# Hybrid decoder layer on one core: the attention stretch with 64-row score tiles, half-width value products, one bias operation a head, sums scaled by Pool, and z tiles ahead of B and C

### What does this kernel compute?

```python
def sliding_window_attention(q, k, v, sinks):
    ...
    scores = jnp.einsum('bnqkgd,bnskd->bnkgqs', qb, kk).astype(jnp.float32) * (HEAD_DIM ** -0.5)
    ...
    bias = -slopes[:, :, None, None] * dist.astype(jnp.float32)[None, None]
    scores = jnp.where(mask[None, :, None, None], scores + bias, -jnp.inf)
    sink = sinks.astype(jnp.float32).reshape(ATTN_KV_HEADS, grp)[:, :, None, None]
    m = jnp.maximum(jnp.max(scores, axis=-1, keepdims=True), sink)
    p = jnp.exp(scores - m)
    probs = p / (jnp.sum(p, axis=-1, keepdims=True) + jnp.exp(sink - m))
    out = jnp.einsum('bnkgqs,bnskd->bnqkgd', probs.astype(v.dtype), vv)

def mamba2_mixer(z, xbc, dt_raw, conv_w, conv_b, dt_bias, a_log, d_skip, norm_w):
    xbc = jax.nn.silu(causal_dwconv(xbc, conv_w) + conv_b)
    ...
    y = ssd_chunked(xs, dt, a_heads, bm, cm) + xs * d_skip[:, None]
    y = y.reshape(bsz, seq, D_INNER) * jax.nn.silu(z)
    # RMS norm within each of the 4 groups, then the product with w_ssm_o
```

### What was edited?

Six things change together. The scores of the two heads of a pair are two products, each over 64 rows of the array, in banks 4 and 5, where before one zero-padded operand gave both heads. The value products write 64 columns a head, in place of 128 of which half were left unread. The bias is added by one operation a head, over 384 columns. The division by the sums moves from VectorE (four operations) to Pool (two). Turned probabilities go to banks 6 and 7 instead of 5 and 6, the value stage and the sums come in the middle of a tile, and ScalarE makes the high part of the next tile ahead of the exponentials. The z tiles come ahead of their x tiles, the first ahead of B and C, with a third z buffer; the Mamba stages of a group hang on its x tile plus two; the early half of the decay stage comes one tile sooner.

```diff
            ("B", 0, "w_in", 0, C_B, 2), ("C", 0, "w_in", 0, C_C, 2)]
-    out += x(0) + x(1) + x(2) + so(0) + [x(3)[0]] + so(1) + [x(3)[1]] + so(2)
+    out = out[:3] + [x(0)[1]] + out[3:] + [x(0)[0], x(1)[1], x(1)[0], x(2)[1], x(2)[0]] + so(0)
+    out += [x(3)[1], x(3)[0]] + so(1) + so(2)
...
 
-    put(3, "decay", 0)
     q0 = LAST_TILE["q", 0]
+    put(LAST_TILE["kvdt", 0] + 1, "rates", 0)
+    put(q0 + 1, "decay", 0)
     for hp in range(HQ // 2):
-        put(q0 + hp + 4, "pv", hp)
         put(q0 + hp + 3, "pt", hp)
-        put(q0 + hp + 2, "probs", hp)
         put(q0 + hp + 1, "scores", hp)
-    put(LAST_TILE["C", 0] + 2, "cb", 0)
+    put(q0 + HQ // 2 + 3, "cb", 0)
     for g in range(SG):
-        z = LAST_TILE["z", g]
+        z = LAST_TILE["x", g] + 2
...
 
-ORDER = ["decay", "pv", "pt", "probs", "scores", "cb", "norm", "y", "xt", "state", "decays",
+
+def middle_stages():
+
+    at = {}
+    q0 = LAST_TILE["q", 0]
+    for hp in range(HQ // 2):
+        at.setdefault(q0 + hp + 4, []).append(("pv", hp))
+        at.setdefault(q0 + hp + 2, []).append(("probs", hp))
+    return at
+
+
+MIDDLE = middle_stages()
+
+ORDER = ["rates", "decay", "pt", "scores", "cb", "norm", "y", "xt", "state", "decays",
...
         ssd0 = cur[0] - arena
-        zt = [put(f"zt{i}", [P, TK, T]) for i in range(2)]
+        zt = [put(f"zt{i}", [P, TK, T]) for i in range(3)]
...
         btok = put("btok", [P, SG, NS])
-        v2 = put("v2", [P, NT, HKV, P])
-        kpad = put("kpad", [P, HKV, 2, T])
+        vv = put("vv", [P, NT, HKV, HD])
+        kk2 = put("kk2", [P, HKV, T])
...
         qt = put("qt", [P, KD, T])
-        dist = put("dist", [P, 2 * P])
+        dist = put("dist", [P, 3 * P])
...
         ysq = put("ysq", [P, TK, T])
-        rs = put("rs", [P, T])
+        rs = place("rs", [P, T], at=tmp_at)
...
             def stage(what, arg):
-                if what == "decay":
+                if what in ("rates", "probs"):
+                    pass
+                elif what == "decay":
...
                     use.claim(4)
-                    mm(bank[4][:, :], qt[:, hp, P:T], kpad[:, g, :, :], start=True, stop=True
-                       ).then_inc(S("bank4_full"), 1)
                     use.claim(5)
-                    mm(bank[5][:, 0:T], qt[:, hp, 0:P], kpad[:, g, :, 0:P], start=True, stop=True
-                       ).then_inc(S("bank5_full"), 1)
+                    halves_of = [slice(HD * hd, HD * hd + HD) for hd in range(2)]
+                    for hd, r in enumerate(halves_of):
+                        mm(bank[4 + hd][:, 0:T], qt[r, hp, P:T], kk2[r, g, :], start=True, stop=True,
+                           skip_group_check=True)
+                    for hd, r in enumerate(halves_of):
+                        mm(bank[4 + hd][:, T:T + P], qt[r, hp, 0:P], kk2[r, g, 0:P], start=False, stop=True,
+                           skip_group_check=True).then_inc(S(f"bank{4 + hd}_full"), 1)
...
                     hp, = arg
-                    pe.wait_ge(S("probs_made"), hp + 1)
+                    pe.wait_ge(S("probs_made"), 2 * (hp + 1))
...
                     res.then_inc(S("bank6_full"), 1)
-                    use.claim(5)
+                    use.claim(7)
                     for hd in range(2):
-                        res = tr(bank[5][:, T + hd * P:T + (hd + 1) * P], sc[hp % 2][:, hd, T:T + P], ident[:, :])
-                    res.then_inc(S("bank5_full"), 1)
-                    use.next(5, 6)
-                    moved["pt", hp] = [(5, use.n[5]), (6, use.n[6])]
+                        res = tr(bank[7][:, hd * P:(hd + 1) * P], sc[hp % 2][:, hd, T:T + P], ident[:, :])
+                    res.then_inc(S("bank7_full"), 1)
+                    use.next(6, 7)
+                    moved["pt", hp] = [(6, use.n[6]), (7, use.n[7])]
...
                     use.claim(7)
-                    o = bank[7][:, :].rearrange("p (h t) -> p h t", h=2)
-                    mm(o[:, :, P:T], v2[:, 0, g, :], pt[:, :, 0, :], start=True, stop=False, skip_group_check=True)
-                    mm(o[:, :, P:T], v2[:, 1, g, :], pt[:, :, 1, :], start=False, stop=True, skip_group_check=True)
-                    mm(o[:, :, 0:P], v2[:, 0, g, :], pt[:, :, 2, :], start=False, stop=True, skip_group_check=True
-                       ).then_inc(S("bank7_full"), 1)
+                    for kc, part, cols in ((0, 0, slice(T + P, 2 * T)), (1, 1, slice(T + P, 2 * T)),
+                                           (0, 2, slice(T, T + P))):
+                        for hd in range(2):
+                            res = mm(bank[7][HD * hd:HD * hd + HD, cols], vv[:, kc, g, :], pt[:, hd, part, :],
+                                     start=part == 0, stop=part > 0, skip_group_check=True)
+                    res.then_inc(S("bank7_full"), 1)
...
                     for m in range(TK):
+                        if m == TK // 2:
+                            for what, *rest in MIDDLE.get(t, []):
+                                stage(what, rest)
...
             def stage(what, arg):
-                if what == "decay":
+                if what == "rates":
...
                     A_(tmp32[:, 3, :], tmp32[:, 2, :], ACT.Ln).then_inc(S("dt_ln"), 1)
+                elif what == "decay":
...
                        ).then_inc(S("bank6_free"), 1)
-                    use.full(5)
-                    A_(pt[:, :, 2, :], bank[5][:, T:2 * T].rearrange("p (h t) -> p h t", h=2), ACT.Copy
-                       ).then_inc(S("bank5_free"), 1)
-                    use.next(5, 6)
+                    use.full(7)
+                    A_(pt[:, :, 2, :], bank[7][:, 0:T].rearrange("p (h t) -> p h t", h=2), ACT.Copy
+                       ).then_inc(S("bank7_free"), 1)
+                    use.next(6, 7)
...
                     use.full(7)
-                    for hd in range(2):
-                        r = slice(64 * hd, 64 * hd + 64)
-                        res = A_(xtb[r, 0, hp, :], bank[7][r, hd * T:(hd + 1) * T], ACT.Copy)
-                    res.then_inc(S("attn_hi"), 1)
+                    A_(xtb[:, 0, hp, :], bank[7][:, T:2 * T], ACT.Copy).then_inc(S("attn_hi"), 1)
...
             for t in range(TD):
-                act.wait_ge(S("pe_tiles"), t + 1)
...
                     silu_next = None
+                for what, *rest in MIDDLE.get(t, []):
+                    stage(what, rest)
+                act.wait_ge(S("pe_tiles"), t + 1)
...
                     elif kind == "z":
-                        if arg >= 2:
-                            act.wait_ge(S("yz_made"), arg - 1)
+                        if arg >= 3:
+                            act.wait_ge(S("yz_made"), arg - 2)
                         for i in range(2):
-                            res = A_(zt[arg % 2][:, 2 * i:2 * i + 2, :], pair[i], ACT.Silu)
+                            res = A_(zt[arg % 3][:, 2 * i:2 * i + 2, :], pair[i], ACT.Silu)
...
                         res.then_inc(freed, 1)
-                for what, *rest in stages_after(t):
+                now = stages_after(t)
+                turn = 1 + max([i for i, s in enumerate(now) if s[0] == "pt"], default=-1)
+                if not any(s[0] == "scores" for s in now):
+                    turn = len(now)
+                for what, *rest in now[:turn]:
...
                 split_dense(t + HL)
+                for what, *rest in now[turn:]:
+                    stage(what, rest)
...
             def stage(what, arg):
-                if what == "decay":
+                if what == "rates":
...
                     res.then_inc(S("a_made"), 1)
+                elif what == "decay":
...
                     if hp >= 2:
-                        dve.wait_ge(S("bank5_full"), pt_full[hp - 2])
-                    use.full(4)
-                    use.full(5)
+                        dve.wait_ge(S("bank7_full"), pt_full[hp - 2])
                     for hd in range(2):
-                        head = 2 * hp + hd
-                        ch.done(V.scalar_tensor_tensor(sc[par][:, hd, 0:T], dist[:, :], SLOPE[head],
-                                                       bank[4][:, hd * T:(hd + 1) * T], ALU.mult, ALU.add)) \
-                            if hd == 0 else \
-                            V.scalar_tensor_tensor(sc[par][:, hd, 0:T], dist[:, :], SLOPE[head],
-                                                   bank[4][:, hd * T:(hd + 1) * T], ALU.mult, ALU.add
-                                                   ).then_inc(S("bank4_free"), 1)
-                    for hd in range(2):
-                        head = 2 * hp + hd
-                        res = V.scalar_tensor_tensor(sc[par][:, hd, T:T + P], dist[:, P:2 * P], SLOPE[head],
-                                                     bank[5][:, hd * P:(hd + 1) * P], ALU.mult, ALU.add)
-                        if hd == 0:
-                            ch.done(res)
-                    res.then_inc(S("bank5_free"), 1)
+                        use.full(4 + hd)
```

(69 more changed lines are left out.)

### What does the profiler show before the change?

One profiled execution on the slowest core, in us unless ns is written; L12 is line 12 of the kernel. 1 busy time (PEld: TensorE's weight loads), 2 busy tenths in 40 slices (PEclk: granted clock), 3 DMA queues, 4 the chain that ended last, 5 costly groups with the idle time before them and its releaser, 6 DMA issues.

```text
span 1512.0 us, 19529 instructions
## 1 busy us (share of the span) xinstructions
PE 1423.5 (94%) x7759; PEld 849.0 (56%) x7759; DVE 552.2 (37%) x1006; ACT 373.0 (25%) x556; POOL 64.2 (4%) x116
## 2 busy tenths in 40 slices
PE   6788978889999998999999999999999999999996
PEld 6777877777788875444444444444444444444442
DVE  5577556666666433221222212212212212212212
ACT  5466455545545432000000001001001000000101
POOL 2000000001013000000000000000000000000000
PEclk9899989999999998999999999999999999999998
DMA  6322333244476476999999999999999999999994
GB/s 206 102 94 84 95 101 104 91 137 170 170 249 248 162 310 285 404 428 429 427 427 430 428 427 428 429 428 427 428 429 429 427 429 429 428 427 429 428 427 198
DMA packets 65453, 477.36 MB, mean 316 GB/s; under 512 B 5665, under 2 KB 6817, under 8 KB 40705
## 3 DMA queue, kind: packets, MB, share of 16 engines
q1 hardware_dynamic: 64560, 473.74, 76.8%
q0 software_dynamic: 848, 3.02, 0.6%
HBM read 475.68 MB, written 1.05 MB: 315 GB/s over the span
## 4 chain that ended last, share of the span: by engine, by line
PE 76%; DVE 3%; ACT 2%; issue 1%; DMA 1%; POOL 0%; DVEq 0%; ACTq 0%
PE bank L784 30%; PE bank L794 15%; PE bank L480 12%; PE bank L808 8%; PE bank L856 5%; PE bank L836 1%; PE bank L818 1%; DVE w_lo L1255 1%; PE bank L587 1%; ACT w_hi L912 1%; DMA raw<-in_w_gate 1%; PE bank L660 0%; PE bank L827 0%; PE bank L638 0%; DMA raw<-in_w_ssm_o 0%
## 5 line engine op out<-in xcount | busy, mean ns | idle before, releaser
L784 PE MATMUL bank<-ring,xe 128*64 128x512 f32 x2048 | 448.4, 596 | 0.8 <-DVE xe L1767 0.8
L784 PEld LDWEIGHTS bank<-ring,xe 128*64 128x64 f32 x2048 | 144.6, 137 | 299.5 <-issue 298.5
L794 PE MATMUL bank<-ring,ae 128*64 128x512 f32 x1024 | 225.3, 592 | 0.0
L1255 DVE TENSOR_TENSOR w_lo<-raw,w_hi 128x2048 fp32r<-128x2048 f32 (+1 forms) x66 | 152.7, 2320 | 92.0 <-ACT w_hi L912 91.9
L480 PE MATMUL bank<-xta,w_hi 128*128 128x256 f32 x912 | 180.2, 298 | 0.2 <-issue 0.2
L1761 DVE TENSOR_TENSOR h<-bank,h 128x512 f32<-128x512 f32 x128 | 82.5, 686 | 255.6 <-PE bank L856 255.6
L1749 DVE TENSOR_SCALAR gg<-bank 128x512 f32<-128x512 f32 x32 | 22.1, 692 | 378.4 <-PE bank L784 378.4
L794 PEld LDWEIGHTS bank<-ring,ae 128*64 128x64 f32 x1024 | 73.4, 137 | 146.5 <-issue 145.8
L480 PEld LDWEIGHTS bank<-xta,w_hi 128*128 128x128 f32 x912 | 152.1, 203 | 1.1 <-issue 0.6
L808 PEld LDWEIGHTS bank<-sel,u 128*128 128x128 f32 x1024 | 126.1, 200 | 23.9 <-issue 22.7
L1196 ACT ACTIVATE gs<-gg 128x512 f32<-128x512 f32 x32 | 20.2, 630 | 462.4 <-DVE gg L1749 462.4
(11 more groups left out here) (294 smaller groups left out, 1323.2 us busy)
## 6 DMA issues: line engine op xcount, KB each, us to landing
ring<-in_w_gu SPq DMA_DIRECT2D x128, 2048.0 KB, 23.5
ring<-in_w_dn SPq DMA_DIRECT2D x64, 2048.0 KB, 22.7
raw<-in_w_in SPq DMA_DIRECT2D x24, 1024.0 KB, 5.0
raw<-in_w_ssm_o SPq DMA_DIRECT2D x8, 1024.0 KB, 5.2
raw<-in_w_gate SPq DMA_DIRECT2D x8, 1024.0 KB, 5.2
raw<-in_w_ckv SPq DMA_DIRECT2D x8, 1024.0 KB, 5.9
raw<-in_w_attn_o SPq DMA_DIRECT2D x4, 1024.0 KB, 5.0
raw<-in_w_out SPq DMA_DIRECT2D x4, 1024.0 KB, 5.3
```

Of the source, the lines that this page charges most:

```text
L784: res = mm(bank[b][SLOTS * n:SLOTS * n + SLOTS, :], xe[:, 2 * k + kk, :], w[:, at:at + TN], start=False, stop=k == GU_TILES - 1 and kk == ...
L794: res = mm(bank[2][SLOTS * n:SLOTS * n + SLOTS, :], ae[:, 4 * q + kk, :], ring[m % RING][:, cols], start=False, stop=q == DN_TILES - 1 and ...
L1255: V.tensor_tensor(w_lo[t % HL][:, :, 0:width], raw[t % RAW][:, :, 0:width], w_hi[t % HL][:, :, 0:width].bitcast(F32), ALU.subtract).then_i ...
```

### How long did it take before?

| what | value |
|---|---|
| median of 3 runs | 1516.38 us (1514.86 to 1519.62) |
| the profiled execution, its time / its span | 1513.88 us / 1512.0 us |
| PE, DVE, ACT, POOL busy over the span | 94%, 37%, 25%, 4% |
| window 40 to 60 us: PE, DVE, ACT busy, granted clock | 17.73, 7.80, 8.88 us; 0.83 |
| window 80 to 100 us | 15.36, 17.93, 12.46 us; 0.91 |
| window 100 to 120 us | 16.87, 15.36, 13.10 us; 0.91 |
| window 120 to 140 us | 15.66, 13.66, 12.02 us; 0.83 |
| window 220 to 240 us | 17.00, 15.28, 12.42 us; 0.91 |
| window 260 to 280 us | 17.53, 12.07, 9.53 us; 1.00 |
| window 640 to 660 us (experts) | 19.90, 3.27, 1.82 us; 1.00; DMA 1.01 of its share |

### What was expected?

The prediction took TensorE as the nearest limit in the attention stretch, with VectorE nearly full and capping the gain. It summed 12 + 4 + 5 + 2 - 10 = 13 us less: 1503.5 us, range 1491 to 1516.

### Faster or slower?

The changed kernel takes 1487.62 us (1485.63 to 1492.07, 4 runs) where the kernel before takes 1515.62 us in the same comparison (4 runs). The profiled execution took 1487.92 us, its span 1486.0 us against 1512.0 us.

What follows compares the result with a forecast made beforehand.

Steps and rivals of the forecast that it cites:

- a charge of 10 us for the group norms: Mamba groups 0 and 2: norms now one tile ahead of the output product, two before; 6 and 4 us lost.
- The clock, forecast at 2 us: TensorE: running steadier, it should be granted a better clock than 0.83 to 0.91, a gain of 2 us.
- The waits, forecast at 12 and 4 us: Attention stretch: about 12 of 14.2 us of bank 5 waits and 4 of 5.3 us for the decays come back.
- The products, forecast at 5 us: Head pairs: two heads side by side on array halves save at least 0.7 us a pair, 5 us over eight.
- capped the gain by VectorE: Attention stretch: VectorE, nearly full at 17.93 of 20 us in one window, caps the gain; losing divisions, it keeps up.

### Why the forecast fell short

**The main cause.** The forecast was 13 us less, and the kernel takes about 26 us less. In the profiled executions all of it is gained by the end of the eight pairs of attention heads: 7.7 us ahead of them and 19.3 us in them. With all of the change but the new tile order the kernel takes 1485.8 us (ratio 0.9813), with the new tile order alone 1513.5 us (ratio 0.9992, interval 0.9973 to 1.0012). So the rebuilt attention, with the earlier decay stage and ScalarE's new order, is the whole gain, and the tile order is neutral. Of the 27.0 us gained by that point, 14.4 us are waits of TensorE that are gone (5.3 to 1.3 us for the decays, 15.9 to 5.5 us among the head pairs), about 5 us are shorter products, and the rest, some 7 us, is mostly the better clock.

**The step that failed: a charge of 10 us for the group norms.** The forecast took 23 us of gain and set 10 us against it, because the norms of Mamba groups 0 and 2 now lie right ahead of the products that read them: 6 us for group 0 and 4 us for group 2. The waits came, 0.9 us for group 0 and 10.5 us for group 2, in sum nearly what was charged, though shared out the other way. Group 0 is cheap because TensorE has other stages in that tile and spends 3.3 us of the chain in a wait for bank 5 that the kernel before had as well; group 2 has nothing behind its norm and stands bare. That the sum of the two comes near 10 us is luck, since neither term is near. But the Mamba tiles as a whole took 174.0 us against 175.5 us before. Three things stand against the waits, none of them in the forecast:

- In this stretch the new waits were not added to the length in full. The same tile order that brings the 11.4 us takes smaller waits away: the waits of the stretch are 26.9 us with it and 21.6 us with the old order under the rebuilt attention, a cost of 5.3 us. On the kernel before, the new order brings 11.7 us of norm waits and the sum goes from 26.2 to 29.7 us, a cost of 3.5 us. When the product of group 2 was moved behind the attention output product, its 10.5 us turned into 8.5 us in front of the next group's stage, since VectorE's queue holds that group's operands behind the norm; 4.1 us of it were a true loss by that pair of traces.
- The order may give a little back among the head pairs, where a z tile has no convolution on VectorE. They take 94.4 us with the old order and 90.7 us with the new one, and 110.0 and 106.6 us with the attention of before. Only 1.6 and 1.0 us of this are waits. The rest is within what the clock alone can do: in the changed kernel with nothing but the product of group 2 moved, the same head pairs with the same waits took 87.7 us.
- The rest of the change helps the Mamba tiles too: with the old order they take 168.5 us where the kernel before takes 175.5 us, and the waits are 21.6 us in place of 26.2 us. The waits for the masked decay products ("gm") fell from 5.0 to 1.9 us, two of them from 1.74 to 0.44 and from 2.54 to 1.19 us, each by one table load. ScalarE's table load of 1.28 us for the silu of a convolved tile now runs while VectorE still convolves (at 154.76 us, the silu at 158.37 us, right behind the convolution). Before, it started once the convolution was done (184.15 us, the silu at 185.44 us), and all that follows came 1.3 us later. The change also lets ScalarE go to that silu before it waits for TensorE's next tile, and from group 1 on the load is early in the kernels that have this and late in those that have not. With only the high part moved ahead it is still late (178.05 us, the silu at 179.34 us). The moved wait was not tried alone, and why the load stood behind the convolution is open.

**The clock, forecast at 2 us, gave some 7 us.** This is the second term that was sized wrong. In the kernel before, up to the end of the head pairs, five tiles behind a wait take 7.6 or 7.7 us where others take 6.1 us: one behind the 5.3 us for the decays and four behind waits of 2.2 to 3.8 us for bank 5. In the changed kernel one such tile of 7.5 us is left, behind the decays and at the start of the head pairs, and two half tiles behind the waits of 2.7 us take 4.1 and 4.3 us in place of 3.1 us. The granted clock went from 0.93 to 1.00 ahead of the head pairs (the slow tile lies just behind this stretch) and from 0.92 to 0.94 in them. Not every wait was followed by a slow tile: in the kernel before the tile behind one wait of 2.4 us took 6.1 us, and in the changed kernel with only the product of group 2 moved, the half tiles behind the same two waits of 2.7 us took 3.6 and 3.1 us, at a clock of 0.98 for the head pairs. So the size of this term varied by 3 us between two executions of the same head pairs. The page "TensorE: Matmul & The Clock Gate" of the Trainium skill, in Part 1, says that the array's clock passes fewer pulses after it was idle and all of them once it is busy; the traces agree, 7.6 us for most tiles behind a wait of over 2 us and 6.1 us for one that is not.

**The waits, forecast at 12 and 4 us, gave 10.4 and 4.0 us.** The forecast gave the new place of the turned probabilities and the order on ScalarE together 12 us. The order is needed: with the high part put back behind the exponentials, all else changed, the kernel takes 1500.4 us, 12.8 us more by the medians and 10.6 us by the ratios, with 14.2 us of waits among the head pairs. VectorE stands 3.83 us for the high part and empties the bank of the value products that much later. The order is not enough: with the high part first as the only change, the kernel before gains 6 us (1510.3 us) and keeps 10.3 us of its waits for bank 5. Which of the other parts takes these away, the place of the turned probabilities, the value stage in mid-tile or the work taken off VectorE, was not tried one by one. What is left in the changed kernel are two waits of 2.7 us, behind convolution tiles. The decays' wait is 5.3 us in the two runs that keep the old stage (the new tile order alone, the high part first alone) and 0.8 to 1.6 us in all that have the rates a tile sooner.

**The products, forecast at 5 us, gave about 5 us.** From start to start and without a wait in them, the value products of a pair went from 1.30 to 0.80 us and its scores from 1.10 to 0.85 us, while its turns went from 0.66 to 0.75 us: 0.66 us a pair, eight times. With the scores made twice, the second set added 0.66 us a pair, 5.3 us in all, and the kernel took 6.1 us more by the medians and 4.9 us by the ratios. So TensorE is the limit there and this time counts nearly in full. Halving 1.30 and 1.10 us would give 0.65 and 0.55 us; both come out longer, by 0.15 and 0.30 us. Since a second set adds only 0.66 us to the 0.85 us of the first, about 0.2 us of the 0.30 us lie at the edges between the scores and what stands around them. The page "TensorEngine Tiling (Array Packing)" of the Trainium skill, under Key Properties, says that different tiles of the array work in parallel and that a change of the tiling mode drains the engine. The first half agrees with the shorter products; whether the time at the edges is that drain was not tried.

**VectorE was not the limit.** The forecast capped the gain by VectorE, and it did not bind: its busy time over the head pairs fell from 76.6 of 110.0 us to 61.5 of 90.7 us. Pool's scaling takes 1.65 us a pair and no wait of TensorE names it. Whether VectorE would bind with the divisions left on it was not tried.

**At the end a little was lost.** The lead was 28.8 us at the first expert product and 26.0 us at the end of the span. The granted clock of the changed kernel from 560 to 580 us was 0.86, where the kernel before had 1.00 from 589 to 609 us, as far behind its first expert product; this difference was not followed further.

### What carries over to other kernels?

When a change moves a producer nearer to its consumer, do not add the new wait to the sum as it stands: list all waits of the stretch, and ask which of them the same in-order queues would have met elsewhere. Here 11.4 us of new waits raised the sum of waits by 5.3 us, and 11.7 us raised it by 3.5 us with the attention of before.

In a loop over three engines, look at what an engine does while another waits for its result: making the next high part ahead of the exponentials, two stages exchanged, was 6 us alone and some 10 us with the rest of the attention rebuilt. Price each wait with the slower clock that may follow it: in the kernel before, from the decays to the end of the head pairs, the tile behind a wait of 2.2 to 5.3 us took 1.5 us longer in five of six cases. And before a difference of a few microseconds between two traces is read as an effect, look for equal code in other runs: here equal head pairs took 90.7 and 87.7 us.

### What did the runs show of the hardware?

Products over 64 rows of the array that write two banks, or over 64 columns, took 0.6 to 0.8 of the time of the full-width ones in this kernel: 0.85 for 1.10 us and 0.80 for 1.30 us a pair, start to start. A second set of the scores right behind the first added 0.66 us. Pool multiplied 128x512 float32 elements in 1.04 us and 128x256 in 0.61 us.

A table load of ScalarE took 1.28 us, and the next operation started at its end; the row of the operation behind it is the load's start plus 1.30 us.

```profile
71.03 1.28 ACT L991 ACT_TABLE_LOAD   x1
...
72.33 0.51 ACT L991 ACTIVATE sc<-sc,stat 128x256 f32<-128x256 f32 x1
```

The page "ScalarE: Activation LUTs" of the Trainium skill, under What ACT_TABLE_LOAD costs, gives about 1283 ns for the load, which this trace repeats, and about 1380 ns for a drain beside it, which does not show here: the operation ahead of this load ended at 71.01 us. The measurement decides, and a switch costs 1.3 us in this kernel.
